# First attention of a transformer on one core: half of the out-projection placed between the heads

### Which function is being tuned?

```python
def hybrid_mixer(n, w_in, b_f, w_out, cos, sin):
    proj = n @ w_in
    qa, ka, va, qb, kb, vb, fb = jnp.split(proj, cuts, axis=-1)
    ...
    oa = dilated_attention(apply_rope(heads(qa), cos, sin) * scale,
                           apply_rope(heads(ka), cos, sin), heads(va))
    logf = jax.nn.log_sigmoid((fb + b_f).astype(jnp.float32))
    ob = forgetting_attention(heads(qb) * scale, heads(kb), heads(vb), logf)
    o = jnp.concatenate([oa.reshape(b, s, A_WIDTH), ob.reshape(b, s, B_WIDTH)], axis=-1)
    return o @ w_out

h = h + hybrid_mixer(rms_norm(h, attn_norm[0]), ...)
```

### Which lines change?

Three things change in the first attention alone.

- One VectorE operation per pair of heads scales the outputs of both heads and both token tiles; before, there were two operations a head. The value products of a pair now share one bank, and two pairs alternate between banks 4 and 5.
- When a pair is scaled, its tile of `tok` is turned (two transposes into the upper half of bank 4 or 5), split by ScalarE and VectorE, and multiplied with the first column half of the weights into banks 2 and 3, all between the operations of the heads that follow. The last pair's tile comes after the last head.
- Two of the weight chunks are split among the heads, beside heads 8 and 12. The other column half of the out-projection follows behind the heads, in banks 0 and 1, and the residual additions read the banks in the new order.

```diff
+            def tile_high(q, j, gain, free):
+                if j == 0:
+                    act.wait_ge(chunk_used, free)
+                act.wait_ge(t_done, T_BANK_BASE[q] + j + 1)
+                nc.scalar.activation(xh[:, j, :], B[4 + j % 2][:, S:2 * S], ACT.Copy, scale=gain).then_inc(t_high, 1)
...
-            softmaxes(0, range(2, 16))
-            high(T_L0O, xh, one, C_HYB_OUT)
-            plain(C_HYB_OUT, 3)
+            def beside_l0(a):
+                if a % 2 == 0 and a >= 4:
+                    tile_high(T_L0O, (a - 4) // 2, one(0), C_HYB_OUT)
+                if a in (8, 12):
+                    split(C_HYB_OUT + a // 4)
+            softmaxes(0, range(2, 16), beside_l0)
+            tile_high(T_L0O, 6, one(0), C_HYB_OUT)
+            tile_high(T_L0O, 7, one(0), C_HYB_OUT)
+            split(C_HYB_OUT + 4)
...
+            def tile_low(q, j, gain):
+                dve.wait_ge(t_high, T_BASE[q] + j + 1)
+                stt(xl[:, j, :], B[4 + j % 2][:, S:2 * S], gain, xh[:, j, :].bitcast(F32), ALU.mult, ALU.subtract)\
+                    .then_inc(t_low, 1)
...
-                def outputs(a):
+                def pair_outputs(a):
                     dve.wait_ge(dve_step, scale_step[a])
                     dve.wait_ge(pv_done, first + a + 1)
+                    z = B[4 + a // 2 % 2][:, 0:4 * HD].rearrange("p (t j d) -> p t j d", t=NT, j=2)
+                    r = rden[:, a - 1:a + 1, :].rearrange("p j t -> p t j").unsqueeze(3).broadcast_to([P, NT, 2, HD])
+                    o = tok[:, :, (a - 1) * HD:(a + 1) * HD].rearrange("p t (j d) -> p t j d", j=2)
+                    tt(o, z, r, ALU.mult).then_inc(o_done, 2)
...
+            def beside_l0(a):
+                if a % 2 == 0 and a >= 2:
+                    tile_low(T_L0O, (a - 2) // 2, one(0))
+                if a in (8, 12):
+                    split(C_HYB_OUT + a // 4)
...
             rest()
-            nc.vector.engine_nop().then_inc(tok_ready, 2)
-            low(T_L0O, xl, xh, one)
-            out_projection(C_HYB_OUT)
+            tile_low(T_L0O, 7, one(0))
+            out_sums(C_HYB_OUT)
...
+            def tile_turn(q, j, done, count):
+                pe.wait_ge(done, count)
+                if j >= 2:
+                    pe.wait_ge(t_low, T_BASE[q] + j - 1)
+                for t in range(NT):
+                    ins = nc.tensor.transpose(B[4 + j % 2][:, S + t * P:S + (t + 1) * P], tok[:, t, j * P:(j + 1) * P], ident)
+                ins.then_inc(t_done, 1)
+
+            def tile_out(q, c0, j, t):
+                c = c0 + j // 4
+                if t == 0:
+                    pe.wait_ge(t_low, T_BASE[q] + j + 1)
+                    if j % 2 == 0:
+                        low_half(c, j % 4 // 2)
+                cols = slice(j % 4 * 512, j % 4 * 512 + 512)
+                ins = product(B[2 + t][:, :], xh[:, j, t * P:(t + 1) * P], xl[:, j, t * P:(t + 1) * P],
+                              wh[:, c % RING, cols], wl[:, c % RING, cols], j == 0, j == KT - 1)
...
+            def other_half(c0):
+                run(group(c0 + 2, 2, [B[0][:, :], B[1][:, :]], 512, None, bank_done))
...
                         if between is not None:
                             between(a)
                         if a + 1 < n:
                             turn(a + 1)
+                        if later is not None:
+                            later(a)
                         values(a)
...
+            def beside_l0(a):
+                if a % 2 == 0 and a >= 2:
+                    tile_turn(T_L0O, (a - 2) // 2, o_done, a)
+                if a % 2 and a >= 3:
+                    tile_out(T_L0O, C_HYB_OUT, (a - 3) // 2, 0)
+            def later_l0(a):
+                if a % 2 and a >= 3:
+                    tile_out(T_L0O, C_HYB_OUT, (a - 3) // 2, 1)
...
             rest()
-            transposes(T_L0O, tok, tokens_ready())
-            out_projection(C_HYB_OUT, T_L0O)
+            tile_turn(T_L0O, 7, o_done, 16)
+            for t in range(NT):
+                tile_out(T_L0O, C_HYB_OUT, 7, t)
+            other_half(C_HYB_OUT)
```

More of the change, by code:

```diff
@@ L146 @@
 T_BASE = [sum(T_TILES[:q]) for q in range(len(T_TILES) + 1)]
-T_BANKS = [2 * (n // 3) for n in T_TILES]
+T_BANKS = [KT if q == 1 else 2 * (n // 3) for q, n in enumerate(T_TILES)]
 T_BANK_BASE = [sum(T_BANKS[:q]) for q in range(len(T_BANKS) + 1)]
@@ L884, in probs, with outputs @@
                     scale_step[a] = step[0]
-                def outputs(a):
+                def pair_outputs(a):
                     dve.wait_ge(dve_step, scale_step[a])
                     dve.wait_ge(pv_done, first + a + 1)
-                    if diff and a % 2:
+                    z = B[4 + a // 2 % 2][:, 0:4 * HD].rearrange("p (t j d) -> p t j d", t=NT, j=2)
+                    r = rden[:, a - 1:a + 1, :].rearrange("p j t -> p t j").unsqueeze(3).broadcast_to([P, NT, 2, HD])
+                    o = tok[:, :, (a - 1) * HD:(a + 1) * HD].rearrange("p t (j d) -> p t j d", j=2)
+                    tt(o, z, r, ALU.mult).then_inc(o_done, 2)
+                def outputs(a):
+                    if not diff:
+                        if a % 2:
+                            pair_outputs(a)
+                        return
+                    dve.wait_ge(dve_step, scale_step[a])
+                    dve.wait_ge(pv_done, first + a + 1)
+                    if a % 2:
                         dve.wait_ge(o_done, first + a)
@@ L892, in outputs @@
                         z = B[4 + a % 2][:, t * dv:(t + 1) * dv]
-                        col = (a // 2 if diff else a) * dv
+                        col = a // 2 * dv
                         o = tok[:, t, col:col + dv]
-                        if diff and a % 2:
+                        if a % 2:
                             ins = stt(o, z, rden[:, a, t:t + 1], o, ALU.mult, ALU.add)
@@ L932, in _, with add_bank @@
             banks_read = [0]
-            def add_bank(t, half, c):
+            def add_bank(t, half, c, first=0):
                 if c is None:
@@ L941, in add_bank, with out_sums @@
                 cols = slice(half * 512, half * 512 + 512)
-                tt(h[:, t, cols], h[:, t, cols], B[2 * half + t][:, :], ALU.add).then_inc(h_ready, 1)
+                tt(h[:, t, cols], h[:, t, cols], B[2 * (half ^ first) + t][:, :], ALU.add).then_inc(h_ready, 1)
+            def out_sums(c0):
+                for half in range(2):
+                    add_bank(0, half, None, 1)
+                    add_bank(1, half, c0 + 2 * half + 1, 1)
+                    if half == 0:
+                        split(c0 + 4)
             def out_projection(c0, more=True):
@@ L1213, in kinds1 @@
                 rope(n, c, banks, *(("cos_q", "sin_q"), ("cos_k", "sin_k"))[g % 2])
-            start, rest = attention(0, 16, lambda a: cs("dilated") if a < 8 else forget_mask[a - 8], 1.0, HD, False)
+            def beside_l0(a):
[3 more added lines that the diff above has]
+                    split(C_HYB_OUT + a // 4)
+            start, rest = attention(0, 16, lambda a: cs("dilated") if a < 8 else forget_mask[a - 8], 1.0, HD, False, beside_l0)
             projections(C_HYB, 0, kinds0, start, forget_masks)
@@ L1459, in projections, with attention @@
                             start()
-            def attention(first, n, operands, v_of, dv, between=None, score_bank=0, turned_bank=6):
+            def attention(first, n, operands, v_of, dv, between=None, score_bank=0, turned_bank=6, later=None):
                 def scores(a):
@@ L1481, in values @@
                     pe.wait_ge(pT_ready, first + a + 1)
-                    if a >= 2:
-                        pe.wait_ge(o_done, first + a - 1)
-                    z = B[4 + a % 2]
+                    if dv == P:
+                        if a >= 2:
+                            pe.wait_ge(o_done, first + a - 1)
+                        z0, z1 = (B[4 + a % 2][:, t * P:(t + 1) * P] for t in range(NT))
+                    else:
+                        if a >= 4 and a % 2 == 0:
+                            pe.wait_ge(o_done, first + a - 2)
+                        z0, z1 = (B[4 + a // 2 % 2][:, t * P + a % 2 * HD:t * P + (a % 2 + 1) * HD] for t in range(NT))
                     pt = prT[:, a % 2, :]
-                    mm(z[:, 0:dv], pt[:, 0:P], v_of(a, 0), start=True, stop=True)
-                    mm(z[:, dv:2 * dv], pt[:, P:2 * P], v_of(a, 0), start=True, stop=False)
-                    mm(z[:, dv:2 * dv], pt[:, 2 * P:3 * P], v_of(a, 1), start=False, stop=True).then_inc(pv_done, 1)
+                    mm(z0, pt[:, 0:P], v_of(a, 0), start=True, stop=True)
+                    mm(z1, pt[:, P:2 * P], v_of(a, 0), start=True, stop=False)
+                    mm(z1, pt[:, 2 * P:3 * P], v_of(a, 1), start=False, stop=True).then_inc(pv_done, 1)
                 def start():
@@ L1502, in rest @@
                             turn(a + 1)
+                        if later is not None:
+                            later(a)
```

(12 more changed lines are left out.)

### What does the profiler show before the change?

The page is one execution under the profiler, slowest core; times in us unless marked ns, Lnnn a source line. Parts: engine busy times, 40 slices in busy tenths (PEclk is TensorE's granted clock), DMA queues, the critical chain, the costliest instruction groups (busy, mean ns, idle before and its releaser), DMA issues.

```text
span 1405.0 us, 19118 instructions
## 1 busy us (share of the span) xinstructions
PE 1305.9 (93%) x7252; PEld 946.3 (67%) x7252; DVE 674.8 (48%) x1399; ACT 549.7 (39%) x1072; POOL 32.4 (2%) x68
## 2 busy tenths in 40 slices
PE   7999899999998999999898799999879987999986
PEld 5877899997877799999777644344357874434432
DVE  6657666666758566666666521111056464111102
ACT  5355544545445454454556321111045542111101
POOL 0000000000002000000200000000000000000000
PEclk9999999999999899999999899999989888999998
DMA  8531455554550265555433869999964096999995
GB/s 342 180 120 62 148 189 185 189 185 150 180 179 3 98 203 188 186 184 188 135 111 131 351 257 422 421 420 421 421 252 140 5 369 235 417 420 421 421 421 238
DMA packets 68570, 336.80 MB, mean 240 GB/s; under 512 B 7888, under 2 KB 8016, under 8 KB 47376
## 3 DMA queue, kind: packets, MB, share of 16 engines
q1 hardware_dynamic: 68400, 335.50, 63.7%
q0 software_dynamic: 96, 0.30, 0.1%
HBM read 334.72 MB, written 1.05 MB: 239 GB/s over the span
## 4 chain that ended last, share of the span: by engine, by line
PE 78%; DMA 7%; DVE 6%; ACT 5%; issue 2%; POOL 1%; SPq 1%; DVEq 0%; ACTq 0%; POOLq 0%
PE bank L1350 15%; PE bank L1352 15%; PE bank L1351 15%; PE bank L1622 13%; DMA expert_part<-stream 7%; PE bank L1649 6%; PE bank L1469 2%; PE bank L1579 2%; DVE w_low L809 2%; PE bank L1477 2%; ACT tok L491 1%; PE bank L1662 1%; ACT w_high L481 1%; PE bank L1426 1%; PE bank L1402 1%
## 5 line engine op out<-in xcount | busy, mean ns | idle before, releaser
L809 DVE TENSOR_TENSOR w_low<-raw,w_high 128x1024 fp32r<-128x1024 f32 (+1 forms) x246 | 285.6, 1212 | 133.5 <-ACT w_high L481 133.3
L481 ACT ACTIVATE w_high<-raw 128x1024 fp32r<-128x1024 f32 (+1 forms) x246 | 241.5, 1042 | 47.1 <-PE bank L1352 46.6
L1622 PE MATMUL bank<-expert_part,slots_x 128*64 128x512 f32 x1024 | 233.0, 593 | 9.3 <-DMA expert_part<-stream 8.0
L1350 PE MATMUL bank<-x_high,w_high 128*128 128x256 f32 (+1 forms) x712 | 202.8, 285 | 3.1 <-DVE x_low L828 2.9
L1351 PE MATMUL bank<-x_low,w_high 128*128 128x256 f32 (+1 forms) x712 | 202.2, 284 | 0.0
L1352 PE MATMUL bank<-x_high,w_low 128*128 128x256 f32 (+1 forms) x712 | 202.1, 284 | 0.0
L1622 PEld LDWEIGHTS bank<-expert_part,slots_x 128*64 128x64 f32 x1024 | 76.8, 137 | 159.0 <-issue 138.2
L1350 PE MATMUL bank<-w_high,x_high 128*128 128x512 f32 (+1 forms) x416 | 164.6, 396 | 4.2 <-DVE x_low L828 2.3
L1352 PE MATMUL bank<-w_high,x_low 128*128 128x512 f32 (+1 forms) x416 | 162.2, 390 | 0.0
L1351 PE MATMUL bank<-w_low,x_high 128*128 128x512 f32 (+1 forms) x416 | 162.2, 390 | 0.0
L1118 DVE SCALAR_TENSOR_TENSOR expert_hid<-expert_gate,combine,bank 128x256 f32<-128x256 f32 x32 | 15.4, 481 | 304.8 <-ACT expert_gate L634 304.8
(11 more groups left out here) (247 smaller groups left out, 1612.5 us busy)
## 6 DMA issues: line engine op xcount, KB each, us to landing
expert_part<-stream SPq DMA_DIRECT2D x164, 1024.0 KB, 18.0
raw<-stream SPq DMA_DIRECT2D x244, 512.0 KB, 5.1
expert_part<-stream SPq DMA_DIRECT2D x56, 512.0 KB, 17.8
const_sb<-const SPq DMA_DIRECT2D x1, 2070.0 KB, 13.5
residual<-x SPq DMA_DIRECT2D x2, 512.0 KB, 4.1
final_gain<-fgain SPq DMA_DIRECT2D x2, 512.0 KB, 8.7
out<-residual SPq DMA_DIRECT2D x2, 512.0 KB, 2.6
small_sb<-small SPq DMA_DIRECT2D x1, 765.0 KB, 5.9
```

The costliest lines, as they stand in the source:

```text
L481: nc.scalar.activation(wh[:, u, cols], raw[:, u, cols], ACT.Copy).then_inc(w_high, 1)
L809: tt(wl[:, u, cols], raw[:, u, cols], wh[:, u, cols].bitcast(F32), ALU.subtract).then_inc(w_low, 1)
L1350: mm(o, ah, bh, start=start, stop=False, **kw)
L1622: ins = mm(B[0][half * CAP:(half + 1) * CAP, :], xg[p // 4 % 2][:, k, x_of], w[k % 4 // 2][:, k % 2 * 512:(k % 2 + 1) * 512], start=k == 0 ...
```

### How fast was the old version?

| what | before |
|---|---|
| time, median of 3 runs | 1406.59 us (1405.9 to 1409.02) |
| the profiled execution's own time | 1406.87 us |
| its span | 1405.0 us |
| TensorE busy | 1305.9 us (93%) |
| VectorE busy | 674.8 us (48%) |
| ScalarE busy | 549.7 us (39%) |
| chain that ended last, TensorE's share | 78% |
| heads and out-projection of the first attention | about 92 to 148 us of the span |

### What did the forecast say?

The prediction took TensorE, busy for all 20 us between the heads, as the limit. Its terms, 4.2 + 2 + 1 + 1.3 - 2, gave 6.5 us more: 1413.1 us, between 1407.5 and 1418.5.

### What happened to the run time?

Change in run time: +0.43%.

The changed kernel took 1411.92 us (median of 5 runs, 1409.73 to 1415.92) against 1405.9 us before in the same session (1404.74 to 1409.02): a ratio of 1.0043, with a 95% interval of 1.0022 to 1.0063. It is slower, by about 6 us. The forecast was 1413.1 us. In the later session some executions of the kernel before and of one variant ran in a slower state, some 20 to 26 us longer at a lower granted clock; every ratio and range of times leaves them out.

A forecast was written before the change was run, and what follows sets the result against it.

The forecast's parts named there:

- The waits of a pair: Between the first attention's heads, TensorE waits some 0.7 us for a turned pair's split in six pairs: 4.2 us.
- The splits of weights among the heads: Two weight splits among the heads delay VectorE's maxima and outputs, say 1 us each.
- Changing over: Between the heads, changing between small and large products on TensorE may cost 1 us.
- The end: Behind the heads: 1.3 us more for the last pair's tile, 2 us less for the partly filled drain.
- The charge: Behind the heads, the last pair's transposes, split and hand-offs have nothing beside them: 1.3 us more.
- The credit: At the last heads, the pipeline's drain that left TensorE waiting on ScalarE and VectorE is partly filled: 2 us less.
- the first three terms: In the first attention: 4.2 us of waits in six pairs, 2 for two weight splits, 1 for changing product sizes.
- The one output operation a pair: In the first attention, a single output operation a pair relieves only VectorE, which is not the limit; no gain counted.

### Why was the prediction right?

**The cause.** The change moved TensorE's work into a stretch in which TensorE was already full, so the move gained nothing, and it added waits for operands that had only just been made. The first half is shown by itself: 36 products without any wait, put at the same places of the kernel before, 8.2 us of work, made the stage 7.90 us longer and the kernel 1.0051 times as long (1.0034 to 1.0068). So is the second. The changed kernel with the products one pair later, so that they no longer wait for the low part of their tile, took 5.54 us a pair: the 3.90 of before plus the 1.61 that was moved, within 0.03. In executions of the same mean granted clock, 0.972, it took 1406.47 and 1406.77 us, the change 1411.72 and 1411.92, and the kernel before 1405.68 to 1406.45: with the waits for the low parts, the last tile's among them, went about 5 of the 5.7 us. (The change ran in an earlier session, in which the kernel before had the same median within 0.2 us.)

That the stretch was full could be read before: TensorE's matmuls were busy for 20.00 of the 20 us from 100 to 120, and the chain of waits stayed on TensorE over the heads. The Trainium skill (Perfetto Trace Analysis, Identifying the Most-Contended Engine) warns that matmul busy time is a poor measure of how close a kernel is to its peak, because matmuls are pipelined, and asks for the share of peak arithmetic and the busy share of weight loads instead. By the latter, 16.01 of 20 us, a fifth would have seemed free. The run with 36 products shows that here hardly any of it was.

**The waits of a pair.** The prediction had TensorE wait some 0.7 us in each of six pairs, 4.2 us in all, for a low part that is written only behind the newest head's exponentials. The mechanism is right: the chain runs through exactly these operations. The size was too high: the wait was 0.47 us as a rule and 2.6 us in all. TensorE arrived when forecast, 3.02 us after the scores' start (3.05 forecast), but the low part was done after 3.44 us and not 3.7: the high part ended 0.37 us behind the exponentials and not 0.48, and the hand-offs took hundredths.

**The splits of weights among the heads**, priced at 1 us each, cost 1.3 us together at most: TensorE waited 0.2 us once and 1.1 us once for outputs that VectorE scaled late, behind 2.35 us of splitting. Of the 1.1 us some 0.6 may be no split's: with the products one pair later, TensorE waited 0.61 us at the same place for outputs that came right behind their values. **Changing over** between small and large products, priced at 1 us, comes out at 0.7 as what remains: six pairs grew by 13.2 us, of which 9.7 is the moved work and 2.8 are waits.

**The end.** The prediction charged 1.3 us for a last tile that is turned and split with nothing beside it, and credited 2 us for the drain of the last heads. The charge held: TensorE waited 1.15 us there, and with products of the other half in that place the way from the end of the heads to the last addition was 2.96 us shorter, 1.1 of them this wait. The credit did not hold, and couldn't in full: in the kernel before, TensorE had waited only 0.66 us for the last exponentials and 0.86 ahead of the transposes. Beside the 1.1 us counted with the splits, the change waits 0.48, 0.66 and 1.15 us in the same place, 2.3 us in all. This part comes out 0.8 us worse, where the prediction had it 0.7 better.

**What was missing: TensorE's clock.** In the change's traced execution the mean granted clock was 0.72 from 139 to 145 us; nine products took 0.43 us and not 0.23, 1.8 us lost. That is the lower of its two levels, 1.2 and not 2.4 GHz, after gaps of 0.66 and 1.15 us close behind one another. With the second gap closed the clock was 1.00 and the products took 0.23 us. That is one traced execution of each, and not every such gap brings the fall: the kernel before had gaps of 0.66 and 0.86 us there and kept 1.00, while with the pair operation alone, after gaps of 0.7 and 0.8 us, its sixteen transposes took 3.37 us and not 1.94. So the gap is shown to go with the fall, not to force it. The Trainium skill (TensorE: Matmul & The Clock Gate, The HAM clock gate) says that the clock is halved or full by how busy the engine has been; the two levels agree with the trace's 0.43 against 0.23 us. Whether the other executions lost these 1.8 us too isn't shown: the mean granted clock is 0.972 in the median for the change's five executions and for sixteen of the kernel before.

**The sum.** In the trace, 2.6 us of waits in the pairs, 1.3 for the splits, 0.7 for changing over, 0.8 at the end and 1.8 of clock make the 7.2 us by which the last residual addition was late. The prediction's terms for the same were 4.2, 2, 1, -0.7 and nothing, 6.5 us. That 6.5 lies near the 6.0 us between the medians is therefore in part luck: the first three terms were 2.6 us too high, the end 1.5 too low, and the clock stood in no term.

**The one output operation a pair** was called no limit, and between these heads it isn't: alone it left a pair at 3.90 us. But the account of the change was too narrow: the same operation also serves the two latent attentions further on. Alone, it made the kernel 0.9968 times as long (0.9952 to 0.9985). In the traces the two latent stages, from the first exponential to the last residual addition, took 48.78 to 48.82 and 55.77 to 55.81 us in the four kernels that have the operation, and 49.39 and 50.10, and 55.94 and 55.97, in the two that haven't: some 0.7 to 1.5 us are the operation's. At a mean granted clock of 0.972 it took 1404.68 us by itself, 1.0 to 1.8 less than the kernel before. Its other executions at a higher clock (1402.08 us at 0.974, 1400.52 at 0.977) make the rest of the ratio, and why the clock was higher in them stays open. So the change has a gain of about 1 us in it that the prediction did not name, and the waits cost somewhat more than the whole kernel's time shows.

### What carries over to other kernels?

Work that fills an engine's gaps must go where that engine has gaps: before moving products between heads, look whether the chain there is on the same engine. Here it was on TensorE between the heads and behind them, and 8.2 us of products cost 7.90. The Trainium skill (Perfetto Trace Analysis, Optimization Strategy) holds that interleaving may help where the most-contended engine changes from one regime to the next; here it did not change. If work is interleaved all the same, let it use what was finished one step earlier: a tile used one pair later took 0.55 us off a pair.

### What was not expected of the hardware?

The clock fell behind small gaps, but not behind every one, and not in one place alone. In the changed kernel it was also low in the ten microseconds behind the last addition; the same stretch of the run that had closed the gap ahead of the last tile is as low. The busy times of the change:

```profile
155.00:165.00 10.00, 6.69 (x33) 6.08 (x34) 6.84 (x14) 6.16 (x13) 0.86 (x2) 0.66 0.01 2
```

And those of the run with the gap closed:

```profile
152.16:162.16 10.00, 6.72 (x34) 6.11 (x35) 6.72 (x13) 6.06 (x13) 0.86 (x2) 0.66 0.04 15
```

In the kernel before the clock stayed at 1.00 from 140 to 180 us, with the same norm between the stages and the same waits of 1.4 and 0.6 us in it. The end of the following feed-forward block was 9.38 us late in the change, 2.17 more than its start. One attention later it is the other way round: in the ten microseconds behind the last residual addition the granted clock is 0.66 in the kernel before (from 479.87 us) and 1.00 in the change (from 487.76), and the change's delay shrank from 7.89 to 5.88 us over that block, whose instructions are the same. So the two traced spans, 1405.0 and 1407.7 us, differ by 2.7 us and the medians by 6.0. One traced execution tells where a stage lost time; what the change costs in all is read from the repeated runs, best from those of the same mean granted clock.
